# Hybrid mLSTM/gMLP trunk with an expert layer: tensors laid out anew in SBUF, and another order of TensorE's work in the router

### Which function is being tuned?

```python
def hybrid_mixer(h, w_in, ...):          # mLSTM heads and gMLP groups side by side
    proj = h @ w_in                      # 1024 x 2048
    ...
    return jnp.concatenate([y_m, y_g], axis=-1) @ w_out

def swiglu(t, w1, w3, w2):
    return (jax.nn.silu(t @ w1) * (t @ w3)) @ w2

def moe_ffn(h, w_router, w1, w3, w2):    # 8 experts, w1 and w3 1024 x 3584, w2 3584 x 1024
    logits = (t @ w_router).astype(jnp.float32)
    top_v, top_i = lax.top_k(logits, 2)
    gate = jax.nn.softmax(top_v, axis=-1)
    combine = jnp.sum(jax.nn.one_hot(top_i, 8) * gate[..., None], axis=1)
    for e in range(8):
        out = out + combine[:, e:e + 1] * swiglu(t, w1[e], w3[e], w2[e])

def reference(x, ...):
    for l in range(2):
        x = x + hybrid_mixer(rmsnorm(x, mix_norm_g[l]), ...)
        h = rmsnorm(x, ffn_norm_g[l])
        x = x + (moe_ffn(h, ...) if l else swiglu(h, dense_w1, dense_w3, dense_w2))
    return rmsnorm(x, final_norm_g)
```

### What was edited?

The order of declaration in SBUF is changed: nine small tensors go first (1,920 bytes after rounding), so that `w13` begins at 16512 + 1920 = 18432 bytes, a multiple of 512; `gT_h`, `gT_l`, `onehotT`, `ident`, `before`, `ones_pp` and `slot_no` follow `hT_l`, and the tiny ones go last. All tensors between, `arena` too, then begin at multiples of 512 bytes. `arena` is cut by 32 floats. What is carved inside `arena` keeps its offsets. In the router, the logit matmuls of the first four blocks of x now stand ahead of the transposes of the last four, and matmuls whose output nobody reads ("fillers", `warm`) are placed in three waits: 2 new ones after these transposes, 4 in place of 2 after the logits, 2 new ones after the ranks, all into PSUM bank 2.

```diff
+        GI, CT = 32, 32
+        wif = sb("wif", [P, 3 * H, 2 * H])
+        prm = sb("prm", [P, P])
+        prmT = sb("prmT", [P, NROWS])
+        wr = sb("wr", [P, KD, E])
+        gate_sum = sb("gate_sum", [P, GI + H])
+        logit_sum = sb("logit_sum", [P, E])
+        neg_half = sb("neg_half", [P, NT * H])
+        expert_no = sb("expert_no", [P, NT, E])
+        top_i = sb("top_i", [P, NT, 8], u32)
+
         w13 = [sb(f"w13_{i}", [P, KH, 2, UF]) for i in range(R13)]
         w13_wide = [w[:].rearrange("p k w f -> p k (w f)") for w in w13]
         w2 = [sb(f"w2_{i}", [P, D]) for i in range(R2)]
...
         hT_h = sb("hT_h", [P, KD, SEQ], fp32r)
         hT_l = sb("hT_l", [P, KD, SEQ], fp32r)
+        gT_h = sb("gT_h", [P, 2, SEQ], fp32r)
+        gT_l = sb("gT_l", [P, 2, SEQ], fp32r)
+        onehotT = sb("onehotT", [P, NT, P], fp32r)
+        ident = sb("ident", [P, P])
+        before = sb("before", [P, P])
+        ones_pp = sb("ones_pp", [P, P])
+        slot_no = sb("slot_no", [P, PASS])
...
-        ARENA = 8896
+        ARENA = 8864
...
-            def warm(times):
+            def warm(times, bank=6):
 
                 for i in range(times):
-                    mm(pb[:, 6, 0:P], ident[:], ones_pp[:], start=True, stop=True)
+                    mm(pb[:, bank, 0:P], ident[:], ones_pp[:], start=True, stop=True)
...
             mixer(1)
 
-            transpose_x(3, 1)
             pe.wait_ge(wrg_r, 1)
             for half in range(2):
+                if half:
+                    transpose_x(3, 1)
+                    warm(2, bank=2)
                 pe.wait_ge(xT_a, half + 1)
                 pe.wait_ge(xT_d, half + 1)
                 for k in range(KH * half, KH * half + KH):
...
             ins.then_inc(lg_ps, 1)
-            warm(2)
+            warm(4, bank=2)
             pe.wait_ge(pick_r, 1)
...
             ins.then_inc(tot_ps, 1)
+            warm(2, bank=2)
```

More of the change, by code:

```diff
@@ L106, in trunk @@
         wqkv = sb("wqkv", [P, 3, H, DH])
-        wif = sb("wif", [P, 3 * H, 2 * H])
-        GI, CT = 32, 32
-        bif = sb("bif", [H, L, 2])
         wspT = sb("wspT", [P, H, P])
         gvb = sb("gvb", [P, MW])
[L112 to L117, removed]
-        sel = sb("sel", [H, H, P])
[L119 to L127, removed]
-        ARENA = 8896
+        sel = sb("sel", [H, H, P])
+        ARENA = 8864
         arena = sb("arena", [P, ARENA])
@@ L182, in trunk @@
         m_g = carve(2 * UF)
-        gT_h = sb("gT_h", [P, 2, SEQ], fp32r)
-        gT_l = sb("gT_l", [P, 2, SEQ], fp32r)
         y_h, y_l = hT_h[:, :, PASS:SEQ], hT_l[:, :, PASS:SEQ]
-        onehotT = sb("onehotT", [P, NT, P], fp32r)
         eT_h, eT_l = (g[:].rearrange("p b s -> p (b s)").rearrange("p (b s) -> p b s", s=PASS) for g in (gT_h, gT_l))
@@ L193, in trunk @@
         logit_part = arena[:, V_AT + KD * CT:V_AT + KD * CT + SEQ]
+        bif = sb("bif", [H, L, 2])
+        ss = sb("ss", [P, NT])
+        var = sb("var", [P, NT])
+        rstd = sb("rstd", [P, NT])
         spare = sb("spare", [1, 1])
@@ L203, in trunk @@
         assert at[0] <= XT_AT
-        top_i = sb("top_i", [P, NT, 8], u32)
         last_f = sb("last_f", [1, 2])
```

### Where does the old version spend its time?

The page is one execution under the profiler, slowest core; times in us unless marked ns, Lnnn a source line. Parts: engine busy times, 40 slices in busy tenths (PEclk is TensorE's granted clock), DMA queues, the critical chain, the costliest instruction groups (busy, mean ns, idle before and its releaser), DMA issues.

```text
span 1409.4 us, 19049 instructions
## 1 busy us (share of the span) xinstructions
PE 1378.2 (98%) x6434; PEld 1137.1 (81%) x6434; DVE 1122.4 (80%) x1069; ACT 908.2 (64%) x867; POOL 178.9 (13%) x302
## 2 busy tenths in 40 slices
PE   8999999999989999999999999999999999999995
PEld 6878888878778888888888888888888888888883
DVE  6786555556788889888988988898898889889885
ACT  5755444447476767776676777677677766767772
POOL 1311000003211111111111111111111111111110
PEclk9999999999999999999999999999999999999997
DMA  9357556533559999999999999899899989989992
GB/s 303 111 165 269 179 180 206 200 119 110 166 175 359 373 334 365 362 371 337 352 369 336 370 359 368 325 364 374 328 371 363 368 327 357 378 325 373 359 336 75
DMA packets 199582, 417.83 MB, mean 296 GB/s; under 512 B 13132, under 2 KB 39860, under 8 KB 199540
## 3 DMA queue, kind: packets, MB, share of 16 engines
q1 hardware_dynamic: 163844, 287.99, 58.3%
q0 software_dynamic: 35504, 129.25, 24.1%
q10 hardware_dynamic: 192, 0.05, 0.0%
HBM read 416.21 MB, written 1.05 MB: 296 GB/s over the span
## 4 chain that ended last, share of the span: by engine, by line
PE 94%; DVE 2%; issue 2%; POOL 1%; ACT 1%; POOLq 0%; DVEq 0%; ACTq 0%
PE pb L1750 43%; PE pb L1771 21%; PE pb L1389 21%; PE pb L1711 2%; PE pb L1758 2%; PE pb L1725 1%; PE pb L1481 1%; DVE s13l L930 1%; PE pb L1405 1%; POOL arena L531 1%; PE pb L1615 0%; DVE arena L1113 0%; PE pb L1525 0%; PE pb L1395 0%; PE pb L1513 0%
## 5 line engine op out<-in xcount | busy, mean ns | idle before, releaser
L930 DVE TENSOR_TENSOR s13l<-w,s13h 128x2048 fp32r<-128x2048 f32 x269 | 614.6, 2285 | 22.0 <-ACT s13h L602 15.6
L602 ACT ACTIVATE s13h<-w 128x2048 fp32r<-128x2048 f32 x269 | 513.1, 1913 | 37.0 <-DMA w<-in_moe_w 36.0
L1750 PE MATMUL pb<-s13h,hT_h 128*128 128x512 f32 x896 | 355.2, 396 | 0.1
L1750 PE MATMUL pb<-s13h,hT_l 128*128 128x512 f32 x896 | 349.4, 390 | 0.0
L1750 PE MATMUL pb<-s13l,hT_h 128*128 128x512 f32 x896 | 349.0, 389 | 0.0
L936 DVE TENSOR_TENSOR s2l<-w,s2h 128x1024 fp32r<-128x1024 f32 x246 | 299.9, 1219 | 14.2 <-PE pb L1389 12.6
L609 ACT ACTIVATE s2h<-w 128x1024 fp32r<-128x1024 f32 x246 | 257.1, 1051 | 6.3 <-DMA w<-in_moe_w 6.3
L551 POOL DMA_DIRECT2D w<-in_moe_w x224 | 118.4, 529 | 901.6 <-DVE s2l L936 888.7
L1750 PEld LDWEIGHTS pb<-s13h,hT_l 128*128 128x128 f32 x896 | 168.1, 188 | 36.3
L1750 PEld LDWEIGHTS pb<-s13h,hT_h 128*128 128x128 f32 x896 | 168.4, 188 | 34.4 <-DVE s13l L930 0.7
L1750 PEld LDWEIGHTS pb<-s13l,hT_h 128*128 128x128 f32 x896 | 168.5, 188 | 33.5
(11 more groups left out here) (246 smaller groups left out, 1124.3 us busy)
## 6 DMA issues: line engine op xcount, KB each, us to landing
w<-in_moe_w SPq DMA_DIRECT2D x224, 1024.0 KB
w<-in_moe_w POOLq DMA_DIRECT2D x224, 512.0 KB, 6.6
w<-in_dense_w SPq DMA_DIRECT2D x40, 512.0 KB
w<-in_w_in SPq DMA_DIRECT2D x15, 1024.0 KB
w<-in_dense_w POOLq DMA_DIRECT2D x21, 512.0 KB, 5.6
w<-in_w_out SPq DMA_DIRECT2D x8, 1024.0 KB
w<-in_dense_w SPq DMA_DIRECT2D x4, 384.0 KB
x_sb<-in_x SPq DMA_DIRECT2D x2, 512.0 KB, 4.7
```

Of the source, the lines that this page charges most:

```text
L602: nc.scalar.activation(s13h[:, n % HI], w13_wide[n % R13], ACT.Copy).then_inc(w13_hi, 1)
L930: V.tensor_tensor(s13l[:, n % LO], w13_wide[n % R13], s13h[:, n % HI].bitcast(fp32), ALU.subtract).then_inc(w13_lo, 1)
L1750: ins = mm(pb[:, q // 2, :], y[:, x, :], v[:, k, :], start=x == 0 and i == 0, stop=x == KD - 1 and i == 2)
```

### How fast was the old version?

| | |
|---|---|
| time, median of 3 runs (lowest, highest) | 1413.86 us (1410.31, 1414.2) |
| the profiled execution's own time | 1411.31 us |
| its span in the profile | 1409.4 us |
| TensorE busy with matmuls | 1378.2 us, 98% |
| VectorE, ScalarE, GpSimd busy | 1122.4, 908.2, 178.9 us |
| moved by DMA | 417.83 MB, mean 296 GB/s |
| chain that ended last | PE 94%, DVE 2%, issue 2%, POOL 1%, ACT 1% |
| fp32r matmuls of `up` (L1750), of `down` (L1771), of the helper `mm3` (L1389) | 3 x 896, 3 x 448, 3 x 368 |
| fp32r matmuls of `scatter` (L1725) | 2 x 36 |

### What did the forecast say?

TensorE was taken to bound the kernel nearly everywhere (94% of the chain), DMA close behind in the expert passes. Likeliest: 2 to 3 us from the router plus perhaps 1 to 2 from `gT`, giving 1410 us, range 1365 to 1415.

### Did it help?

Change in run time: -0.41%.

The kernel after the change takes 1405.83 us (median of 9 runs, 1402.92 to 1407.73), the kernel before, timed beside it, 1411.52 us (9 runs, 1409.1 to 1414.2). The ratio is 0.9959, with a 95% interval of 0.9946 to 0.9973: 5.7 us, or 0.4%, faster. The profiled execution after took 1404.89 us, its span is 1403.0 us.

A forecast was written before the change was run, and what follows sets the result against it.

The forecast's parts named there:

- the router gives 2 to 3 us: Router: fillers keeping TensorE busy in short waits speed the first gather, 6.52 us against 3.73 later; 2 to 3 us expected.
- the logits moved forward were already covered by a wait, a few tenths: Router: logit matmuls moved forward were already covered by a wait, so they give only a few tenths of a us.
- the 11 ns between a step of `up`, 227 ns, and a plain fp32 record, 216 ns, may be fp32r's own or the address's: Matmuls of `up`: the 11 ns belong to fp32r itself or to operands beginning 128 bytes past a multiple of 512.
- the branch to which one chance in three was given: Passes, dense stage, mixers: the address causes the 11 ns; 42 us saved under the DMA cap, 1369 us with the router.
- 1 to 2 us from the stationary `gT` on top: Layout, if the address does not cause the 11 ns: perhaps 1 to 2 us from stationary `gT` beyond the router's gain.
- The way to the other side: Router: fillers delay ranks or gather behind VectorE's selection, or stand in the path at a cold clock; about 2 us lost, 1416 us.

### Why was the prediction right or wrong?

The prediction was 1410 us in a range of 1365 to 1415, with faster a little more likely than no change; it was formed on a median of 1413.86 us for the kernel before, so it meant a gain of some 4 us, 2 to 3 from the router and 1 to 2 from the layout. Measured were 1405.83 us against 1411.52 us, 5.7 us. The range and the direction held, the division of the gain did not: all of it is the layout's. That the total came as close as it did is luck, since a router gain of 2 to 3 us that did not come and a layout gain that was put some 3 us too small nearly cancel.

**The main cause.** The measured gain comes from `gT_h`, `gT_l` and `onehotT`, the activations that stand still in the array while the 512 columns of a weight tile stream past. Before, they began 320 bytes past a multiple of 512 and the weights 128 past, a distance of 192 bytes; after, the distance is 0. With only those three tensors moved to the weights' 128 and everything else as before, the kernel took 1406.31 us against 1411.73 us, ratio 0.9966 (0.9954 to 0.9978). With all new addresses and the old router it took 1403.83 us, ratio 0.9943 (0.9925 to 0.9962). It is the distance that counts, and not the address: with the three tensors 192 bytes past and the weights at 0, the distance of before, the steps of the down-projection are again those of before and the kernel took 1410.35 us; with the three 128 or 320 bytes past and the weights at 0 it took 1418.4 and 1420.44 us, more than before. A step of a down-projection matmul falls from 229 ns in the mean to 227; there are 168 in a pass and 8 passes, and 24 in each of eleven dense units; `onehotT` serves only the 72 matmuls of `scatter`, and its share was not measured apart. From the chain of waits the passes give 3.9 us and the dense stage 0.8 us, 4.7 in all, and 5.7 us were measured with an interval of about 3.8 to 7.6.

**Step: "the router gives 2 to 3 us".** This failed. With the router's part alone the kernel took 1411.52 us against 1411.23 us, ratio 0.9999 (0.9986 to 1.0011). The prediction read the first gather at 6.52 us as time on the path that a faster clock would give back. The gather did get shorter in the profiled execution, 5.08 us with the router's part alone. What followed hardly moved: the first `up` needs `hT_l`, and VectorE comes to it only behind a subtraction of 2.29 us for a weight tile, so `up` started 6.18 us after the gather's start with the gather at 5.08 us, and 6.27 us after it with the gather at 6.52 us. Only what a gather takes beyond some 6 us was on the path. Before, that also made VectorE late for the low part of a later weight tile, and the chain of waits runs from the gather to the `up` that waited for it, by 0.26 us:

```profile
395.68 6.54 PE pb L1711 x32
...
407.78 8.52 PE pb L1750 x36
```

From the start of the first gather to that of the second it took 515.56 - 395.68 = 119.88 us before and 516.83 - 397.41 = 119.42 us with the router's part alone. So at most 0.5 us of the 1.4 us were on the path, in that one pair of executions. Nor was the shorter gather the fillers' work: with the old router it took 5.14 us at all new addresses, and 5.40 us with only the three `gT` tensors moved. Nor did the fillers keep the clock up. The 4 us ahead of the gather and the 4 us from its start (stretch, length, busy us, and last the granted clock, DMA share, GB/s), in the kernel before, then with the router's part alone, then with the new addresses and the old router:

```profile
391.68:395.68 4.00, 1.72 (x17) 1.43 (x16) 3.53 (x19) 3.57 (x3) 0.38 (x1) 0.86 0.00 0
395.68:399.68 4.00, 4.00 (x19) 4.00 (x20) 3.08 (x15) 3.99 (x5) 0.00 (x0) 0.50 0.02 4
```

```profile
393.41:397.41 4.00, 2.91 (x25) 2.40 (x24) 3.52 (x19) 3.56 (x3) 0.39 (x1) 0.91 0.00 0
397.41:401.41 4.00, 4.00 (x24) 4.00 (x25) 3.07 (x15) 3.99 (x5) 0.00 (x0) 0.67 0.02 4
```

```profile
391.72:395.72 4.00, 1.73 (x17) 1.43 (x16) 3.52 (x19) 3.56 (x3) 0.38 (x1) 0.92 0.00 0
395.72:399.72 4.00, 4.00 (x24) 4.00 (x25) 3.07 (x15) 3.99 (x5) 0.00 (x0) 0.65 0.01 4
```

The fillers make TensorE busier ahead of the gather, 2.91 us instead of 1.72, and the clock still falls to its 1.2 GHz level. In its first 4 us the gather is granted 0.67 with them and 0.65 without.

A gather at the full clock was no gain either. With the fillers, the three `gT` tensors at 192 bytes past and the weights at 0, it took 3.81 us, and `up` started 6.18 us after its start as well (399.28 - 393.10). The low level then fell on that `up`, where TensorE is what the kernel waits for. In the 3 us from its start seven matmuls began, with steps of 427 ns between them (400.27 to 400.70 us) instead of 227, some 1.4 us lost by this estimate:

```profile
399.28:402.28 3.00, 3.00 (x7) 2.42 (x8) 1.68 (x2) 2.97 (x5) 0.00 (x0) 0.50 0.87 285
```

**Step: "the logits moved forward were already covered by a wait, a few tenths".** No gain showed: from the last residual add to the gather it took 8.34 us before and 8.33 us with the router's part alone.

**Step: "the 11 ns between a step of `up`, 227 ns, and a plain fp32 record, 216 ns, may be fp32r's own or the address's".** It is not the address: with stationary and moving operand both at multiples of 512 bytes, a step of `up` is still 2.72/12 = 227 ns. So the branch to which one chance in three was given, and which made up the lower half of the range down to 1365 us, did not come. What sets those 11 ns is not shown.

**Step: "1 to 2 us from the stationary `gT` on top".** The tensor was the right one, and the term was too small by more than half: 4.7 us by the chain of waits. The reason was not the one that the prediction had. It looked for operands off a multiple of 512 bytes; with the three tensors moved to 128 past, where nothing is at such a multiple, most of the gain was there. The trace of the kernel before had the size: six `down` matmuls at 1.37 to 1.38 us against 1.36 for half of an `up`'s twelve, 0.014 us times 28 per pass times 8 passes is 3 us without any further assumption:

```profile
629.79 1.37 PE pb L1771 x6
631.17 2.72 PE pb L1750 x12
633.89 1.38 PE pb L1771 x6
```

Some matmuls behind each group of transposes became faster as well.

**The way to the other side**, fillers that delay the ranks or the gather, or stand in the path while the clock stays low, and cost 2 us, was not seen. The clock did fall, but the gather began no later after the last residual add, and the ratio with the router's part alone is 0.9999. The 1416 us given for that case lie above the stated range, which ends at 1415.

The page "TensorE: Matmul & The Clock Gate" of the Trainium skill, section "Back-to-back issue gap", puts the isolated gap of one matmul of 512 columns at about 216 ns, and a step in a stream of weight loads and matmuls at about 131 ns. The plain fp32 records of 512 cycles here take 5.18/24 = 215.8 ns in a stream, and the fp32r matmuls of 512 columns 227 ns at best; no run here shows 131 ns.

The same page, section "Step-by-step: what each phase is for", says that "Loading the next tile's weights doesn't steal SBUF read bandwidth from the running matmul." The runs here speak against it: with both tensors in fp32r, the step depended on where the stationary operand lay against the moving one, 227 ns in the mean at a distance of 0 and 233 at a distance of 128 or 320 bytes. The measurement decides that the load is not free at every distance; that the two reads collide is the likely reading of it, not something a trace shows.

### What carries over to other kernels?

When the trace shows the same matmul in two pitches, compare where the two operands begin within 512 bytes: in this kernel, moving three declarations so that stationary and moving tensors lay alike was worth 0.34% of the time, while a half-done alignment (weights at 0, activations 128 or 320 bytes off) cost 0.4 to 0.6%. A piece that recurs a thousand times is worth its difference in nanoseconds, read from the total of many repeats. And before a short stage is sped up, look at what the next one waits for: here another engine's queue absorbed about 1 us of the 1.4 us by which a gather got shorter.

### What did the runs show of the hardware that was not expected?

A stream of fp32r matmuls of 512 columns, each with its own stationary 128 x 128, has a step of 226.7 ns (2.72/12) at the full clock when both operands begin alike within 512 bytes, and a fixed pattern of steps otherwise: 229, 232, 226 ns at a distance of 192 bytes, 241, 232, 231, 232, 228, 232 at 128, 236 and 231 in turn at 320. The pattern depends on the distance, not on the addresses: it was the same at 320 against 128 and at 192 against 0.

It also reaches matmuls whose own operands lie alike. With `gT` at a distance of 320 bytes from the weights the twelve of the `up` behind each `down` took 2.748 us instead of 2.720 (median, from the starts in nanoseconds), the first six at 231, 231, 236, 228, 233, 231 ns and the rest at 227. Other distances (64, 256, 384) were not tried, so that the pattern repeats every 512 bytes, and not every 256, is not shown; that whole steps of 512 change nothing is: the blocks of `gT` lie 512 bytes apart, and in the kernel before every `down` between two `up` took 1.374 or 1.375 us, whichever block it used. Whether plain fp32 matmuls follow the same rule is open too: in the kernel after, a step between two transposes is 108 ns instead of 109 and the step into them 232 ns instead of 237, while a gather took 3.57 us in every kernel.
